# Experts of a mixture layer: three weight slots of 2 MB, 80 tokens to a pass, w1 ahead of w3

**Profile.** How to read it: one execution, slowest core, us unless ns; L and a number is a source line. 1 busy time by engine, 2 the same in 40 slices (tenths; PEclk the granted TensorE clock), 3 DMA queues, 4 the chain that set the end, 5 groups by cost and what they waited for, 6 DMA issues and landing times.

```text
span 1673.1 us, 47430 instructions
## 1 busy us (share of the span) xinstructions
PE 1551.8 (93%) x21620; PEld 1192.8 (71%) x21620; DVE 617.6 (37%) x947; ACT 263.5 (16%) x538; POOL 128.7 (8%) x189
## 2 busy tenths in 40 slices
PE   6889999999999996999999997699999999999986
PEld 3156446557855573899996443388999999999972
DVE  4745666652035659565653307400000000001005
ACT  2020000000032437112211003111001000000123
POOL 0002222220000014021200000000000000000000
PEclk9979999999999998799989998799999999999998
DMA  9989999994130000000004742259999999999931
GB/s 364 427 311 369 326 342 338 343 371 149 48 127 32 19 24 1 3 4 4 4 28 153 302 137 102 99 225 358 393 385 397 400 399 384 399 401 381 401 146 50
DMA packets 96220, 382.50 MB, mean 229 GB/s; under 512 B 12955, under 2 KB 45970, under 8 KB 67058
## 3 DMA queue, kind: packets, MB, share of 16 engines
q1 hardware_dynamic: 77524, 313.78, 48.1%
q0 software_dynamic: 18432, 67.12, 10.9%
q10 hardware_dynamic: 160, 0.05, 0.0%
HBM read 378.78 MB, written 2.13 MB: 228 GB/s over the span
## 4 chain that ended last, share of the span: by engine, by line
PE 85%; DVE 9%; DMA 3%; issue 2%; ACT 1%; SPq 0%; DVEq 0%; ACTq 0%
PE bank L2056 20%; PE bank L1584 16%; PE bank L1777 11%; PE bank L2087 10%; PE bank L1937 6%; PE bank L1587 5%; DMA arena<-in_mod_w_dram 2%; PE bank L1553 2%; PE bank L2032 2%; PE bank L1784 1%; PE bank L1700 1%; PE bank L1597 1%; PE bank L1638 1%; PE bank L2111 1%; PE bank L1649 1%
## 5 line engine op out<-in xcount | busy, mean ns | idle before, releaser
L2056 PE MATMUL bank<-arena 128*64 128x96 f32 x8192 | 345.9, 245 | 4.3 <-DVE arena L1495 2.1
L2056 PEld LDWEIGHTS bank<-arena 128*64 128x64 f32 x8192 | 343.6, 136 | 5.0 <-issue 5.0
L1584 PE MATMUL bank<-arena 128*128 128x512 f32 (+2 forms) x800 | 270.3, 500 | 1.3 <-ACT arena L745 1.3
L1584 PEld LDWEIGHTS bank<-arena 128*128 128x128 f32 (+1 forms) x800 | 151.3, 189 | 119.7 <-issue 108.9
L1777 PE MATMUL bank<-arena 64*64 64x32 f32 (+2 forms) x5952 | 209.0, 233 | 22.5 <-DVE arena L1241 10.4
L1777 PEld LDWEIGHTS bank<-arena 64*64 64x64 f32 x5952 | 203.9, 147 | 30.9 <-issue 12.1
L1048 DVE SCALAR_TENSOR_TENSOR arena<-arena 128x1024 f32<-128x1024 f32 x128 | 163.7, 1285 | 104.2 <-DMA arena<-in_mod_w_dram 103.7
L1501 DVE TENSOR_TENSOR arena<-arena,bank 128x192 f32<-128x192 f32 x32 | 11.3, 354 | 461.4 <-ACT arena L979 461.4
L2087 PE MATMUL bank<-arena 128*64 128x96 f32 x4096 | 173.2, 246 | 2.0 <-issue 2.0
L2087 PEld LDWEIGHTS bank<-arena 128*64 128x64 f32 x4096 | 171.1, 137 | 2.4 <-issue 2.4
L1937 PE MATMUL bank<-arena 128*128 128x512 f32 x256 | 111.9, 595 | 0.0
(11 more groups left out here) (316 smaller groups left out, 1158.2 us busy)
## 6 DMA issues: line engine op xcount, KB each, us to landing
arena<-in_exp_w_dram SPq DMA_DIRECT2D x192, 1024.0 KB, 6.7
arena<-in_mod_w_dram POOLq DMA_DIRECT2D x128, 512.0 KB, 6.4
arena<-in_mod_w_dram SPq DMA_DIRECT2D x16, 2048.0 KB, 10.2
arena<-in_w_in_dram SPq DMA_DIRECT2D x15, 2048.0 KB, 17.5
arena<-in_w_out_dram SPq DMA_DIRECT2D x12, 768.0 KB, 6.3
arena<-parked_rows SPq DMA_DIRECT2D x1, 4096.0 KB, 15.7
arena<-in_w_out_dram SPq DMA_DIRECT2D x4, 1024.0 KB, 4.8
arena<-in_mla_w_uq_dram SPq DMA_DIRECT2D x1, 3072.0 KB, 11.7
```

Source lines behind the costliest of these rows:

```text
L1584: last = nc.tensor.matmul(bank[n % 8][0:w, 0:t1 - t0], wring[g % 3][:, k, j:j + w], xT[:, k, t0:t1], start=(k == 0), stop=(k == KT - 1))
L2056: last = nc.tensor.matmul(bank[2 * (f // 2) + w][q, (f % 2) * WIN:(f % 2 + 1) * WIN], ering[(2 * (k // 4) + w) % 6][:, k % 4, f * P:(f + 1 ...
```

**Old kernel.**

| what | value |
| --- | --- |
| time, median of 3 | 1678.79 us |
| profiled execution, its own time | 1674.74 us |
| its span in the trace | 1673.1 us |
| PE / PEld / DVE / ACT busy | 93% / 71% / 37% / 16% |
| granted TensorE clock, mean | 0.961 of full speed |
| share of the chain at L2056 and L2087 | 20% and 10% |
| expert weights | 192 transfers of 1 MB, median 6.7 us from issue to landing |

**Computes.**

```python
def moe(u, router_w, router_b, w1, w3, w2):
    ...                       # top 2 experts of one group for each token, with gates
    out = jnp.zeros_like(u)
    for e in range(N_EXPERTS):
        hdn = jax.nn.silu(u @ w1[e]) * (u @ w3[e])
        out = out + gates[..., e:e + 1] * (hdn @ w2[e])
    return out
```

**Modification.** The ring has three slots of 2 MB in place of six of 1 MB. A partition gets 16 KB in one run per piece in place of 8 KB. An expert has two pieces of w1, two of w3 (in turn) and two of w2. The rows of w2 are now spread over the partitions as p * 4 + f, so the up part picks hidden columns 4 apart. On TensorE the order becomes w1 first half, w3 first half, w1 second half, w3 second half; w1 is complete (`h1_mm`) before the last piece of w3. WIN is 80 and ROUNDS 4. The sigmoid and the first product wait for `h1_mm`, and the second product for `h_mm`.

```diff
@@ -34,7 +34,7 @@
 C_HEADS, C_KD, C_VD = 4, 64, 128
 C_W = C_HEADS * C_VD
 N_EXPERTS, N_GROUPS, D_EXPERT = 16, 4, 512
-WIN, ROUNDS = 96, 3
+WIN, ROUNDS = 80, 4
 ROUTE_SCALE = 2.5
 ALPHA = 2 ** 0.25
 LN_EPS, RWKV_GN_EPS, KK_EPS = 1e-5, 64e-5, 1e-12
@@ -436,7 +436,7 @@
         xg = cols(x0 + 4096, KT, PAIRS + WIN)
         ys = cols(x0 + 14336, KT, PAIRS + WIN)
         yt = cols(x0 + 4096, ST, D)
-        ering = [cols(o0 + 2048 * s, 4, BANK) for s in range(6)]
+        ering = [cols(o0 + 4096 * s, 8, BANK) for s in range(3)]
         hot = cols(o0 + 12288, LT, PAIRS)
         hotT = cols(o0 + 13312, ST, LAT)
         assert o0 + 14336 <= rw0
@@ -571,30 +572,31 @@
             def piece_used(n, i):
-                if i < 6:
-                    sp.wait_ge(sem("ew_used"), n * 9 + (i + 1))
-                elif i < 8:
+                if i == 2:
+                    sp.wait_ge(sem("h1_mm"), n + 1)
+                elif i == 3:
                     sp.wait_ge(sem("h_mm"), n * 2 + 2)
-                elif i < 11:
-                    sp.wait_ge(sem("ew_used"), n * 9 + 6 + (i - 7))
+                elif i == 5:
+                    sp.wait_ge(sem("y_mm"), n * 4 + 4)
                 else:
-                    sp.wait_ge(sem("y_mm"), n * 4 + 4)
+                    sp.wait_ge(sem("ew_used"), n * 3 + (1, 2, 0, 0, 3)[i])
             def expert(n, e, first):
-                for i in range(12):
-                    if i >= 6:
-                        piece_used(n, i - 6)
+                for i in range(6):
+                    if i >= 3:
+                        piece_used(n, i - 3)
                     elif not first:
-                        piece_used(n - 1, i + 6)
-                    flat = ering[i % 6].rearrange("p a b -> p (a b)")
-                    if i < 8:
+                        piece_used(n - 1, i + 3)
+                    flat = ering[i % 3].rearrange("p a b -> p (a b)")
+                    if i < 4:
                         w = t["exp_w1" if i % 2 == 0 else "exp_w3"][0]
                         src = w[bass.ds(e, 1)].rearrange("a (p k) n -> p (a k n)", k=KT)[
-                            :, 4 * BANK * (i // 2):4 * BANK * (i // 2 + 1)]
+                            :, 8 * BANK * (i // 2):8 * BANK * (i // 2 + 1)]
                     else:
-                        src = t["exp_w2"][0][bass.ds(e, 1), P * (i - 8):P * (i - 7), :].rearrange("a p n -> p (a n)")
-                    sp.dma_start(flat, src).then_inc(sem(f"ew_in{i % 6}"), 16)
+                        src = t["exp_w2"][0][bass.ds(e, 1)].rearrange("a (p f) n -> p (a f n)", f=4)[
+                            :, 2 * D * (i - 4):2 * D * (i - 3)]
+                    sp.dma_start(flat, src).then_inc(sem(f"ew_in{i % 3}"), 16)
             sp.wait_ge(sem("mix_mm"), 8)
             expert(0, 0, True)
@@ -974,8 +976,8 @@
             def expert(n, first):
                 start = act.value_load(starts[0:1, bass.ds(n, 1)], min_val=0, max_val=PAIRS)
+                act.wait_ge(sem("h1_mm"), n + 1)
                 for half in range(2):
-                    act.wait_ge(sem("h_mm"), n * 2 + half + 1)
                     nc.scalar.activation(hs[:, half], split(bank[2 * half][:, 0:2 * WIN], 2, WIN),
                                          ACT.Sigmoid).then_inc(sem("silu"), 1)
...
+            nc.vector.tensor_scalar(mid2, off, float(2 * WIN - PAIRS), None, ALU.add)
...
@@ -1496,11 +1503,12 @@
             def expert(n):
                 for half in range(2):
-                    dve.wait_ge(sem("h_mm"), n * 2 + half + 1)
                     dve.wait_ge(sem("silu"), n * 2 + half + 1)
                     nc.vector.tensor_tensor(hs[:, half], hs[:, half], split(bank[2 * half][:, 0:2 * WIN], 2, WIN),
                                             ALU.mult).then_inc(sem("h_1"), 1)
+                for half in range(2):
                     dve.wait_ge(sem("h_1"), n * 2 + half + 1)
+                    dve.wait_ge(sem("h_mm"), n * 2 + half + 1)
                     nc.vector.tensor_tensor(hT[:, 2 * half:2 * half + 2], hs[:, half],
                                             split(bank[2 * half + 1][:, 0:2 * WIN], 2, WIN), ALU.mult).then_inc(
                                                 sem("h_out"), 1)
@@ -2052,36 +2060,31 @@
                     pe.wait_ge(sem("h_out"), n * 2)
                 def up(w, f, k):
-                    for q in (slice(0, 64), slice(64, P)):
-                        last = nc.tensor.matmul(bank[2 * (f // 2) + w][q, (f % 2) * WIN:(f % 2 + 1) * WIN],
-                                                ering[(2 * (k // 4) + w) % 6][:, k % 4, f * P:(f + 1) * P][:, q],
+                    for q in range(2):
+                        last = nc.tensor.matmul(bank[2 * (f // 2) + w][64 * q:64 * q + 64, (f % 2) * WIN:(f % 2 + 1) * WIN],
+                                                ering[(2 * (k // 8) + w) % 3][:, k % 8, 256 * q + f:256 * q + 256:4],
                                                 xw[:, k, :], start=(k == 0 and f % 2 == 0), stop=(k == KT - 1),
                                                 skip_group_check=True)
                     return last
-                for j in range(3):
-                    for w in range(2):
-                        pe.wait_ge(sem(f"ew_in{2 * j + w}"), n * 32 + 16)
-                        for f in range(4):
-                            for k in range(4 * j, 4 * j + 4):
-                                last = up(w, f, k)
-                        last.then_inc(sem("ew_used"), 1)
-                for w in range(2):
-                    pe.wait_ge(sem(f"ew_in{w}"), n * 32 + 32)
-                for half in range(2):
-                    for w in range(2):
-                        for f in range(2 * half, 2 * half + 2):
-                            for k in range(12, 16):
-                                last = up(w, f, k)
-                    last.then_inc(sem("h_mm"), 1)
+                for i in range(4):
+                    w, j = i % 2, i // 2
+                    pe.wait_ge(sem(f"ew_in{i % 3}"), n * 32 + 16 * (i // 3 + 1))
+                    for f in range(4):
+                        for k in range(8 * j, 8 * j + 8):
+                            last = up(w, f, k)
+                        if i == 3 and f % 2:
+                            last.then_inc(sem("h_mm"), 1)
+                    if i < 3:
+                        last.then_inc(sem("h1_mm" if i == 2 else "ew_used"), 1)
                 if not first:
                     pe.wait_ge(sem("y_out"), n * 4)
                 for f in range(4):
                     if f % 2 == 0:
                         pe.wait_ge(sem("h_out"), n * 2 + f // 2 + 1)
-                    pe.wait_ge(sem(f"ew_in{2 + f}"), n * 32 + 32)
-                    down = ering[2 + f].rearrange("p a b -> p (a b)")
+                        pe.wait_ge(sem(f"ew_in{1 + f // 2}"), n * 32 + 32)
+                    down = ering[1 + f // 2].rearrange("p a b -> p (a b)")[:, (f % 2) * D:(f % 2 + 1) * D]
                     for m in range(KT):
                         for q in (slice(0, 64), slice(64, P)):
                             last = nc.tensor.matmul(bank[4 + m // 4][q, (m % 4) * WIN:(m % 4 + 1) * WIN],
@@ -2090,7 +2093,7 @@
                                                     skip_group_check=True)
                         if f == 3 and m % 4 == 3:
                             last.then_inc(sem("y_mm"), 1)
-                        elif m == KT - 1:
+                        elif f == 1 and m == KT - 1:
                             last.then_inc(sem("ew_used"), 1)
             expert(0, True)
```

More of the change, by code:

```diff
@@ L460, in build_program @@
         excl = split(small[:, 480:512], 2, N_EXPERTS)
+        mid2 = small[:, 384:400]
         pair_at = [small[:, 512 + 2 * i:514 + 2 * i] for i in range(2)]
@@ L1468, in _ @@
             nc.vector.tensor_scalar(mid, off, float(WIN - PAIRS), None, ALU.add)
+            nc.vector.tensor_scalar(mid2, off, float(2 * WIN - PAIRS), None, ALU.add)
             V(nc.vector.tensor_scalar(base, base, float(-WIN - PAIRS), None, ALU.add))
-            V(nc.vector.tensor_tensor(mid, mid, base, ALU.min))
-            V(nc.vector.tensor_tensor(mid, late, mid, ALU.mult))
+            nc.vector.tensor_tensor(mid, mid, base, ALU.min)
+            V(nc.vector.tensor_tensor(mid2, mid2, base, ALU.min))
+            nc.vector.tensor_tensor(mid, late, mid, ALU.mult)
+            V(nc.vector.tensor_tensor(mid2, late, mid2, ALU.mult))
             V(nc.vector.tensor_tensor(late, late, base, ALU.mult))
             nc.vector.tensor_scalar(mid, mid, float(PAIRS), None, ALU.add)
+            nc.vector.tensor_scalar(mid2, mid2, float(PAIRS), None, ALU.add)
             V(nc.vector.tensor_scalar(late, late, float(PAIRS), None, ALU.add))
@@ L1477, in _ @@
             nc.vector.tensor_copy(starts[:, N_EXPERTS:2 * N_EXPERTS], mid[0:1, :])
-            nc.vector.tensor_copy(starts[:, 2 * N_EXPERTS:3 * N_EXPERTS], late[0:1, :])
```

(4 more changed lines are left out.)

**Predicted.** TensorE was taken to bound the expert stage: up 28.7 us plus down 9.0 make 37.7 us an expert, 5.8 more, 92 us over 16; less a few us for start-up stalls, 1766 us, range 1728 to 1802.

**Outcome.** New time over old: 1.0697, so slower.

| what | before | after |
| --- | --- | --- |
| time, median | 1679.43 us (4 runs) | 1794.1 us (4 runs, 1789.97 to 1798.12) |
| ratio to before | | 1.0697 (95% interval 1.0671 to 1.0722) |
| span of the profiled execution | 1673.1 us | 1795.1 us |
| from the first up matmul to the last down matmul | 515.9 us | 633.6 us |

The change makes the kernel 7% slower.

The account below looks back on a forecast made before the run.

Parts of the forecast that it names:

- TensorE sets the end of the expert stage: Expert stage: TensorE works without a gap, 31.9 us per expert before the change, 16 times; transfers need about 29.6 us.
- the stepped load costs a dense load again: Up part's weight loads: a step of four adds 54 ns to the 53 ns of 64 contiguous columns, about 107 ns.
- the record of the up part: Up part: column halves load side by side, so at least 53 ns, estimated 56 with overhead; 512 take 28.7 us.
- The load row: Weight loads of the up part: the step of four was to add 54 ns to a load of 64 columns.
- The down part: Down-projection of each expert: narrowing to 80 columns cuts a record to 35 ns, so it takes 9.0 us.
- Start-up stalls: Stalls at start-up that slower matmuls hide: a few us taken off the forecast.
- An expert with more than 80 pairs: Expert stage: an expert with over 80 tokens would start 48 more passes, far above the range; chance 4%.
- The strongest way to the other side: Expert stage: step of four is free, PE needs 27 us, transfers at 29.6 set pace; 1637 us; faster overall 0.24.

**Why the prediction was right, and which term was small.**

**The main cause of the measured outcome** is the step of four elements with which the up part reads its stationary columns. With adjacent columns and the rest of the change kept, the kernel took 1644.1 us in place of 1794.1, and with the step alone put into the old kernel, 1815.03 us in place of 1674.05 for the old one beside it. In both, a weight load took 215 ns with the step and 136 without it, and with the step the matmul records came every 59.5 to 59.6 ns, whether 80 or 96 columns were streamed. Without the step the pace goes with the streamed width (41.7 ns at 96 columns; 34.6 at 80, in the down part), so streaming set it before, and loading sets it after.

**That TensorE sets the end of the expert stage** was right: 31.9 us an expert before, 39.4 after. Over the last 14 experts TensorE was busy for all of the 446.50 us before and for 551.44 of 551.46 us after.

**That the stepped load costs a dense load again** was the step of the prediction that carried its sign. It came from one other line of the old kernel (`ub[:, tt, k:D:KT]`), where 128 stepped columns took 298 ns, while 128 adjacent ones took 189 elsewhere. The step there is KT = 16 elements, and that a step of four costs the same was assumed. It holds at four, but not for every step: two elements cost nothing and three half a load again. So the sign came out right partly by luck. The page on TensorE of the Trainium skill ("TensorE: Matmul & The Clock Gate", section "LDWEIGHTS (loading the stationary operand)") puts a load at P / 1.2 ns, by the number of columns P; from that figure, 64 columns are an estimated 53 ns. By that rule, the trace agrees for adjacent columns, where 64 more of them took 189 - 136 = 53 ns. It does not hold for steps of three elements and more, where the same 64 columns took 177 and 215 ns in place of 136.

**The mis-sized term** is the record of the up part. The prediction took half of a stepped load of 107 ns, as two column halves load side by side, and a few ns of overhead: 56 ns. Measured were 59.6. 512 x 3.6 ns x 16 = 29.5 us, and the forecast was 28 us short (1766 against 1794.1). The load row, too, grew by more than the 54 ns put down for it, from 136 to 215 ns. A better basis was in the old trace: tiles of 64 columns in another stage, which stream 32 or 64 columns, came every 29.8 ns (9.55 us for 320 records), and that number already holds an overhead. Doubled it is 59.6, and times 1.5 it is within 0.1 ns of the 44.7 that a step of three gave: the overhead grows with the load. That loads set the pace of those tiles is an inference from these two matches.

**The small terms.** The down part was put at 9.0 us and took 8.85. Start-up stalls that slower matmuls would hide were put at a few us: TensorE stood idle for 4.2 us of the expert stage before and 2.2 after. An expert with more than 80 pairs, given 4%, did not occur: 12288 records are 16 passes of 768.

**Why a step of four costs double.** Steps of one and two elements left the loads at 136 and 139 ns and an up piece at 4.74 and 4.75 us for 127 and 128 records, about the pace at which 80 columns stream (34.6 ns a record in the down part); three gave 44.7 ns and 177; four gave 59.6 and 215. Four reads of an f32 operand span one or two 16-byte lines at steps one and two, three lines at step three, and four at step four, and above two lines the record goes as the number of lines: 29.8 x 3/2, 29.8 x 4/2. At a step of 16 elements every read also has a line of its own, as at four, and the 128 stepped columns took 109 ns more than the adjacent ones, again one dense load (2 x 53 ns) and not several: the cost does not go on growing with the step. The page "SBUF — State Buffer" of the Trainium skill (section "Door 1: The DMA port swizzle") says that SBUF has 16-byte lines, that full rate needs at least two hits to a line, and that four fp32 can be stepped over for free. The first two agree with these runs. The last does not, if it means a step of four: that costs the full double here, and two is the largest step shown to be free. That lines cause it is an inference from five sizes of step; where a line begins was not moved, and no type but f32 was tried.

**The strongest way to the other side** was said to be that the step costs nothing and transfers set the pace at about 1637 us. Its condition was false, but its price was near: with the step taken away the kernel took 1644.1 us, bound by transfers at 29.5 us an expert (29.6 had been put down).

**What the narrower pass brings** is 40 us, once the columns are adjacent: with adjacent columns and large slots, 96 columns took 1684.24 us and 80 took 1644.1. TensorE would need 26.6 us an expert; the transfers allow 29.5, so more than half of the 5.3 us is not to be had. Larger slots and the new order gain nothing of their own: with adjacent columns and 96 to a pass the kernel took 1.0049 of the time before (1.0018 to 1.008).

**What to carry to other kernels.**

When a layout change makes a transfer tidier, look at what it does to the reads of the stationary operand. Here 16 KB runs for w2 were paid for with a step of 16 bytes in every weight load of the up part, and cost 150 us; a split into pairs of rows (step two) has the same runs for nothing. To price such a thing from an old trace, look for tiles of the same number of columns that are bound by their loads, take their pace from start to start, multiply it by the price of the step (1.5 at three f32 elements, 2 at four, none at two here), and compare it with the streaming pace of the new width: the larger one counts. A narrower pass pays only down to the larger of the loading pace and the transfers.

**What the runs showed of the hardware.**

- The pace of f32 weight loads in 64-column tiles goes by the step in SBUF: 44.7 ns a record at three elements and 59.6 at four; at one and two it stayed hidden behind the streaming of 80 columns. The streamed width, 80 or 96 columns, makes no difference once loading sets the pace (59.6 and 59.5 ns at a step of four).
- The DMA busy share does not say how far transfers are from their limit. With 96 columns and large slots it was 0.99 to 1.00, at 392 to 397 GB/s and with TensorE never waiting; with 80 columns it was 1.01, at 426 GB/s and with TensorE waiting. The rows are those of 1300 to 1400 us, first at 96 columns and then at 80:

```profile
1300.00:1400.00 100.00, 100.00 (x2412) 100.00 (x2410) 6.87 (x15) 7.58 (x18) 0.00 (x0) 1.00 0.99 397
```

```profile
1300.00:1400.00 100.00, 95.38 (x2611) 92.33 (x2608) 8.09 (x20) 7.27 (x20) 0.00 (x0) 1.00 1.01 426
```

- Runs of 8 KB for w2 in place of 16 KB cost 426 against 429 GB/s, which the time does not show (1644.1 and 1642.97 us).
- With adjacent columns and 80 to a pass TensorE waited for transfers 81 times in the 96 pieces of the expert stage, 1.9 us at the longest, and kept its granted clock of 1.00, the level of 2.4 GHz, throughout.
